# First splits of a product made in the block ahead, output stored tile by tile, attention pairs interleaved

## The diff under test

- The first weight piece of fourteen more products is split in the block ahead: ab_uv, ab_out, down0, cv_out, down1, b_qk, lora, rkv0, rkv1, ff1_0, c_qk, d_qk, ff1_1 and ff2_1. In five of them (ab_out, down0, cv_out, down1, ff2_1) the left operand's first share is split there too, into buffers of its own.
- The output is stored tile by tile in the last product's block.
- In the windowed attention one context pair follows every second latent pair.
- The scan writes to a new buffer y, and k of the second half is loaded in the scan's block. The block of down1 uses the gain and bias rows' buffers that the first stack holds already.

```diff
-    def hi_early(self, act, host):
+    def hi_early(self, act, host, x=None):
...
         self.wait_for_slot(act, p)
+        if x is not None:
+            self.nc.scalar.copy(x[1], x[0])
         self.nc.scalar.copy(hi, raw).then_inc(self.hi_made, 1)
...
-    def lo_early(self, dve, host):
+    def lo_early(self, dve, host, x=None):
...
         dve.wait_ge(self.hi_made, p + 1)
+        if x is not None:
+            self.nc.vector.tensor_tensor(x[2], x[0], x[1].bitcast(F32), ALU.subtract)
...
+        def pair(self, p):
+            slot = weights.slot[self.first + p]
+            if self.ahead and (p == 0 or slot == PIECES):
+                return [x[:] for x in self.ahead]
+            return self.hi[:, slot], self.lo[:, slot]
...
                         nc.scalar.activation(root[:, tiles[0]:tiles[-1] + 1], stats[:, tiles[0]:tiles[-1] + 1], ACT.Sqrt).then_inc(squared, 1)
+                        weights.hi_early(act, host)
                         act.wait_ge(chained, 1)
...
                             nc.vector.tensor_scalar(hn[:, t, :], src[:, t, :], root[:, t:t + 1], None, ALU.mult).then_inc(normed, 1)
+                    weights.lo_early(dve, host)
...
                                 if g + 1 < G:
                                     weights.hi(act)
+                                else:
+                                    act.wait_ge(multiplied, 2)
+                                    weights.hi_early(act, down, left.share(0))
...
                                 if g + 1 < G:
                                     weights.lo(dve)
+                                else:
+                                    weights.lo_early(dve, down, left.share(0))
...
                             dve.wait_ge(pool_done, g + 1)
+                        weights.lo_early(dve, "ab_out", left.share(0))
...
+                        act.wait_ge(copied, 2)
+                        weights.hi_early(act, "ab_out", left.share(0))
                         for g in range(4):
                             act.wait_ge(pool_mm, g + 1)
...
                             nc.vector.tensor_tensor(zc[:, j, :], zc[:, j, :], inv[:], ALU.mult).then_inc(normed, 1)
+                        weights.lo_early(dve, "cv_out", left.share(0))
...
+                            if j == 2:
+                                act.wait_ge(applied, 2)
+                                weights.hi_early(act, "cv_out", left.share(0))
...
+                    if store:
+                        for i, t in enumerate(tiles):
+                            sp.wait_ge(added, i + 1)
+                            sp.dma_start(out_dram[0, (t - CTX_T) * P:(t - CTX_T + 1) * P, :], resid[:, t, :]).then_inc(stored, 16)
+                        sp.wait_ge(stored, 16 * T)
...
+                                elif left.ahead:
+                                    act.wait_ge(hidden_squared, 2)
+                                    weights.hi_early(act, down, left.share(0))
...
+                            if left.ahead:
+                                weights.lo_early(dve, down, left.share(0))
...
-        pairs = [(job, j) for job in jobs for j in range(4)]
+        short = [(job, j) for job in jobs for j in range(4) if not job[1]]
+        pairs = []
+        for job in jobs:
+            for j in range(4):
+                if job[1]:
+                    pairs.append((job, j))
+                    if short and j % 2:
+                        pairs.append(short.pop(0))
...
                         act.wait_ge(weights.piece_used, first + j + 1)
                         if j >= 2:
                             act.wait_ge(shifted, j - 1)
+                        if j == J - 1 and then is not None:
+                            weights.hi_early(act, then)
...
+                        if j == J - 1 and then is not None:
+                            weights.lo_early(dve, then)
                         p = raw[:, j % 2, :]
                         dve.wait_ge(copied, 2 * j + 2)
...
+                    if k_next is not None:
+                        sp.dma_start(flat_of(k_next), parked_rkv[:, 2 * TOK:4 * TOK]).then_inc(k_loaded, 16)
+                        sp.wait_ge(k_loaded, 16)
...
-        with stage():
-            with nc.Block() as block:
-                @block.sync
-                def _(sp):
-                    sp.dma_start(out_dram[0].rearrange("(t p) d -> p t d", p=P), resid[:, CTX_T:TOK_T, :]).then_inc(stored, 16)
-                    sp.wait_ge(stored, 16)
```

More of the change, by code:

```diff
@@ L549, in build, with __init__, ring @@
     class LeftOperand:
-        def __init__(self, host, source, n_tok):
+        def __init__(self, host, source, n_tok, ahead=True):
             self.source = source
             self.plan = [(k0 + at) for k0, nk, _, _ in dict(MAIN)[host] for at in range(0, nk, 2)]
-            slots = PIECES + (host in THIRD_SLOT)
-            self.hi = sb("left_hi", [P, slots, 2, n_tok], F32R)
-            self.lo = sb("left_lo", [P, slots, 2, n_tok], F32R)
             self.first = weights.first_piece[host]
+            self.n_tok = n_tok
+            self.ahead = [sb(f"left_ahead_{x}", [P, 2, n_tok], F32R) for x in ("hi", "lo")] if ahead else None
+        def ring(self):
+            slots = PIECES if self.ahead else PIECES + (weights.slot[self.first + len(self.plan) - 1] == PIECES)
+            self.hi = sb("left_hi", [P, slots, 2, self.n_tok], F32R)
+            self.lo = sb("left_lo", [P, slots, 2, self.n_tok], F32R)
+            return self
+        def pair(self, p):
[3 more added lines that the diff above has]
+            return self.hi[:, slot], self.lo[:, slot]
         def share(self, p):
-            k = self.plan[p]
-            slot = weights.slot[self.first + p]
-            return self.source(k), self.hi[:, slot], self.lo[:, slot]
+            return self.source(self.plan[p]), *self.pair(p)
         def __call__(self, p, kk, i):
-            slot = weights.slot[self.first + p]
+            hi, lo = self.pair(p)
             cols = slice(i * P, (i + 1) * P)
-            return self.hi[:, slot, kk, cols], self.lo[:, slot, kk, cols]
+            return hi[:, kk, cols], lo[:, kk, cols]
     def setup_stage():
@@ L740, in _, with out_product_ln_stage @@
                         last.then_inc(mm_done, 1)
-    def out_product_ln_stage(name, source, g_row, b_row, gate):
+    def out_product_ln_stage(name, left, g_row, b_row, gate, affine):
         tiles = list(range(CTX_T, TOK_T))
@@ L748, in out_product_ln_stage @@
         with stage():
-            left = LeftOperand(name, source, SEQ)
-            lng, lnb = sb("ln_gain", [P, D]), sb("ln_bias", [P, D])
+            left.ring()
+            lng, lnb = affine
             gated = sb("gated", [P, 2, BANK])
@@ L833, in _, with out_product_ln_features_stage @@
                         nc.gpsimd.tensor_tensor(resid[:, t, :], resid[:, t, :], lnb[:], ALU.add).then_inc(biased, 1)
-    def out_product_ln_features_stage(name, x, g_row, b_row, gate, following, hT, affine, first_host):
+    def out_product_ln_features_stage(name, x, left, g_row, b_row, gate, following, hT, affine, first_host):
         mod = mods[following]
@@ L852, in out_product_ln_features_stage @@
         with stage():
-            left = LeftOperand(name, lambda k: x[:, k:k + 2, :], SEQ)
+            left.ring()
             gated = sb("gated", [P, 2, BANK])
@@ L1028, in ffn1_stages @@
             act_T = sb("ffn_hidden", [P, FK, SEQ])
+            down = f"down{layer}"
+            left = LeftOperand(down, lambda k: act_T[:, k:k + 2, :], SEQ)
             with stage():
@@ L1084, in _ @@
                             side_sums(dve, up)
-            out_stage(f"down{layer}", act_T, f"ffn_ln_g{layer}", f"ffn_ln_b{layer}")
+            out_stage(down, act_T, left, f"ffn_ln_g{layer}", f"ffn_ln_b{layer}")
     lat_tiles = list(range(CTX_T, TOK_T))
@@ L1171, in _ @@
                         side_sums(dve, "ab_uv", "ab_z")
+            left = LeftOperand("ab_out", lambda k: mixT[:, k:k + 2, :], SEQ)
             with stage():
@@ L1241, in sgu_pool_mixer @@
             dump("mixT", mixT[:])
-            out_stage("ab_out", mixT, "mix_ln_g0", "mix_ln_b0")
+            out_stage("ab_out", mixT, left, "mix_ln_g0", "mix_ln_b0")
     def conformer_mixer(hT, affine, out_stage):
@@ L1247, in conformer_mixer @@
             zc = sb("conv_out", [P, DK, SEQ])
+            left = LeftOperand("cv_out", lambda k: zc[:, k:k + 2, :], SEQ)
             with stage():
@@ L1407, in _ @@
                                                  scale=cols[:, 0, j:j + 1]).then_inc(applied, 1)
-            out_stage("cv_out", zc, "mix_ln_g1", "mix_ln_b1")
+                            if j == 2:
+                                act.wait_ge(applied, 2)
+                                weights.hi_early(act, "cv_out", left.share(0))
+            out_stage("cv_out", zc, left, "mix_ln_g1", "mix_ln_b1")
     all_tiles = list(range(TOK_T))
@@ L1435, in out_product_rms_stage @@
             product = sb("product", [P, T, D])
```

(56 more changed lines are left out.)

27 lines of the change are left out of this document (13 added, 14 removed).

## What the kernel has to compute

```python
# first stack, layer i
y = mixer(x * (1 + scale) + shift)            # i = 0: gated spatial mixing + pooling, i = 1: conformer convolution
x = layer_norm(ALPHA * x + (1 + gate) * y)
y = (gelu(g) * v) @ w_down                    # g, v = split(depthwise_conv(h @ w_up))
x = layer_norm(ALPHA * x + (1 + gate) * y)

# second stack, layer i
u = rms_norm(h, g) * (1 + scale) + shift
p = u @ w_in                                  # i = 0: RWKV-7 scan | windowed attention with sink
o = concat(first_half(p), second_half(p)) @ w_out   # i = 1: neighbourhood attention | global attention
h = h + gate * rms_norm(o, g_post)
h = h + gate * rms_norm(square(relu(modulated(h) @ w_ff1)) @ w_ff2, g_post_ff)
```

## Baseline

| | |
|---|---|
| time, median of three (lowest, highest) | 3851.96 us (3849.61, 3855.06) |
| profiled execution | 3844.36 us, span 3842.6 us |
| mean granted clock of TensorE | 0.92 |
| TensorE busy | 3218.4 us (84%) |
| VectorE busy | 2260.3 us (59%) |
| ScalarE busy | 1297.2 us (34%) |
| TensorE idle until VectorE's weight_lo, token products L511 | 96.0 us in 13 waits |
| the same, feature products L412 | 55.6 us in 11 waits |
| output transfer, 2048 KB | issued at 3835.10 us |

### Profiler output for the unedited kernel

The page is one execution under the profiler, slowest core; times in us unless marked ns, Lnnn a source line. Parts: engine busy times, 40 slices in busy tenths (PEclk is TensorE's granted clock), DMA queues, the critical chain, the costliest instruction groups (busy, mean ns, idle before and its releaser), DMA issues. The chain is left out here.

```text
span 3842.6 us, 62307 instructions
## 1 busy us (share of the span) xinstructions
PE 3218.4 (84%) x26174; PEld 2603.4 (68%) x26174; DVE 2260.3 (59%) x3957; ACT 1297.2 (34%) x2197; POOL 114.0 (3%) x160
## 2 busy tenths in 40 slices
PE   6679999976999958975764766999998889869998
PEld 5468877644887747743753755888786677658786
DVE  7578866686787556767455455454333646663344
ACT  1233334324333332144423325122233326542243
POOL 0000000200000000000101100000000000000000
PEclk9889999988999979977997988999999899979999
DMA  7335452102334212310000012222112232022221
GB/s 283 103 123 180 173 166 105 68 22 61 122 143 139 88 49 107 123 51 20 5 21 29 5 48 88 97 102 110 67 65 88 99 122 78 1 82 94 83 103 55
DMA packets 64375, 342.38 MB, mean 89 GB/s; under 512 B 15200, under 2 KB 16736, under 8 KB 28384
## 3 DMA queue, kind: packets, MB, share of 16 engines
q1 hardware_dynamic: 61856, 330.75, 24.5%
q0 software_dynamic: 2240, 7.64, 0.6%
HBM read 327.58 MB, written 10.79 MB: 88 GB/s over the span
## 5 line engine op out<-in xcount | busy, mean ns | idle before, releaser
L263 DVE TENSOR_TENSOR weight_lo<-weight_ring,weight_hi 128x1024 fp32r<-128x1024 f32 x355 | 437.1, 1234 | 170.6 <-ACT weight_hi L248 165.4
L248 ACT CAST weight_hi<-weight_ring 128x1024 fp32r<-128x1024 f32 x355 | 369.2, 1043 | 153.3 <-PE banks L414 63.0
L412 PE MATMUL banks<-hT_hi.1,weight_hi 128*128 128x512 f32 x864 | 348.8, 404 | 24.1 <-PEq L376 22.8
L414 PE MATMUL banks<-hT_hi.1,weight_lo 128*128 128x512 f32 x864 | 342.7, 397 | 0.0
L413 PE MATMUL banks<-hT_lo.1,weight_hi 128*128 128x512 f32 x864 | 342.6, 397 | 0.0
L412 PEld LDWEIGHTS banks<-hT_hi.1,weight_hi 128*128 128x128 f32 x864 | 164.3, 190 | 64.1 <-issue 26.1
L413 PEld LDWEIGHTS banks<-hT_lo.1,weight_hi 128*128 128x128 f32 x864 | 164.4, 190 | 38.0 <-issue 1.4
L414 PEld LDWEIGHTS banks<-hT_hi.1,weight_lo 128*128 128x128 f32 x864 | 163.9, 190 | 38.4
L412 PE MATMUL banks<-hT_hi.3,weight_hi 128*128 128x512 f32 (+1 forms) x512 | 175.4, 343 | 10.4 <-DVE weight_lo L263 10.4
L414 PE MATMUL banks<-hT_hi.3,weight_lo 128*128 128x512 f32 (+1 forms) x512 | 174.2, 340 | 0.0
L413 PE MATMUL banks<-hT_lo.3,weight_hi 128*128 128x512 f32 (+1 forms) x512 | 174.2, 340 | 0.0
(11 more groups left out here) (645 smaller groups left out, 7786.0 us busy)
## 6 DMA issues: line engine op xcount, KB each, us to landing
weight_ring<-ff SPq DMA_DIRECT2D x64, 1024.0 KB, 4.8
weight_ring<-ada SPq DMA_DIRECT2D x48, 1024.0 KB, 4.8
weight_ring<-up SPq DMA_DIRECT2D x44, 1024.0 KB, 4.8
weight_ring<-ada_ffn SPq DMA_DIRECT2D x24, 1024.0 KB, 4.9
weight_ring<-down SPq DMA_DIRECT2D x20, 1024.0 KB, 4.8
first_blocks.1<-ada_mix SPq DMA_DIRECT2D x12, 1024.0 KB, 16.0
weight_ring<-ada_mix SPq DMA_DIRECT2D x12, 1024.0 KB, 4.9
weight_ring<-cv_in SPq DMA_DIRECT2D x8, 1024.0 KB, 4.8
```

Of the source, the lines that this page charges most:

```text
L248: self.nc.scalar.copy(hi, raw).then_inc(self.hi_made, 1)
L263: self.nc.vector.tensor_tensor(lo, raw, hi.bitcast(F32), ALU.subtract).then_inc(self.lo_made, 1)
L412: nc.tensor.matmul(out, w_hi, x_hi, start=first, stop=False)
L414: return nc.tensor.matmul(out, w_lo, x_hi, start=False, stop=last)
```

## Timing with the edit

The edit saved 1.2% of the run time.

The changed kernel takes 3805.34 us (median of four runs, 3803.02 to 3810.49) against 3851.51 us of the kernel before on the same chip: ratio 0.9883, 95% interval 0.9871 to 0.9894, so 45 us less (41 to 50). The profiled execution after has a span of 3801.2 us, 41.4 less than the one before.

What follows compares the result with a forecast made beforehand. It took the kernel as mostly split-precision matrix products, TensorE busy 84% of the span but idle at block starts. Terms 19 + 16 + 6 + 5 + 4 + 8 = 58 us off 3852 gave 3794; predicted 3795 us, range 3775 to 3816.

Steps and rivals of the forecast that it cites:

- The five starts with both splits: ab_out, both down products, cv_out, last ff2: 4.5 us saved in each of three, 3.5 and 2.5 in two; 19 us together.
- all of the 4.5 us: Last down product: time from ScalarE's first splitting at 3640.19 to the first product at 3644.71, saved where both splits move ahead.
- The nine starts with the weight split: Nine products losing the weight split alone: 2.4 us each at most, 1.3 where the copy precedes evacuations; 16 us.
- The clock: After the long pause the clock is at 0.58 over 3646 to 3650; about 2 us in each of three stages, 6 us.
- with a pause of 2.5 us instead of 7 it should stay up: At product starts, the shorter pause keeps TensorE's clock up, worth about 2 us in each of three stages.
- The mixed pairs: Windowed attention: the slow clock period still comes, but mixing context and latent pairs uses VectorE's idle half; 8 us.
- The load of k: Between two halves it holds VectorE for 6.08 us, of which a bare block border remains; 5 us gained.
- the output: Goes out in four parts behind the four additions, leaving a quarter of a 7.5 us transfer after the last; 4 us.
- The way to a slower kernel: Copies end fourteen blocks as much later as next ones start earlier; latent pairs cost 20 us net; about 3863 us, chance 0.04.

## Afterwards

### Why the prediction was right in direction and range, and where its terms were not

The time forecast was 3795 us (3775 to 3816), a gain of 58 us; it came out at 3805.34 us, a gain of 45 us (41 to 50). The range held because it was wide: the terms for the clock and for the mixed pairs were too large, and a lengthening of the scans was not in it. The main cause of the gain is the splitting of the first weight piece, and in five products of the first left share, in the block ahead: with all fourteen put back into their own blocks the kernel took 3838.44 us, and TensorE's waits for VectorE's weight_lo were again 97.1 and 55.3 us, where the kernel before has 96.0 and 55.6; with the early splits alone it took 3826.37 us. They are 27 to 30 of the 45 us.

- **The five starts with both splits, forecast 19 us, were 16.3.** The prediction said that in three of them, which it did not name, ScalarE and VectorE were waiting for TensorE anyway, so that all of the 4.5 us go. Taken for the two down products and the last ff2, it held for down0 (pause 8.3 to 3.8 us). It failed for down1 (8.3 to 6.0) and the last ff2 (7.0 to 4.7), where VectorE's two subtractions, 2.4 us, end the block later. In the last ff2 VectorE did wait 4.9 us, but the subtractions were written behind the last square; moved ahead of it, the pause fell by a further 2.3 us. In the block ahead of down1 VectorE works without a wait from 1204.7 to 1213.9 us, in side sums and then the last convolution steps with the subtractions among them, so there they have no hole to go into; this is read from the trace and was not tried. ab_out gave 4.5 and cv_out 2.7 us, against 3.5 and 2.5 taken for two starts.
- **The nine starts with the weight split, forecast 16 us, were 15.9, or 13.5 with what the inserted casts cost ahead of the transposes (0.6 us in each of four blocks).** Eight gave 1.1 to 3.0 us, about what was taken; rkv0 lost 1.35 us. Its first work is a set of rotation products that need no weight piece, while the early cast and subtraction hold up the last evacuation and shift of the block ahead. With this one split put back the pause shrank from 6.47 to 5.12 us, and TensorE waited for nothing inside rkv0 in either kernel.
- **The clock, forecast 6 us, gave nothing that can be told from its own wander.** The step "with a pause of 2.5 us instead of 7 it should stay up" failed in both halves: the pauses of the two down products and the last ff2 became 3.8, 6.0 and 4.7 us, and a shorter one did not keep the clock up either. With the pause cut from 7.0 to 4.7 us the granted clock was 0.50 (1.2 GHz) from 1.3 to 3.3 us after the last product's start, and with the two subtractions moved ahead and a pause of 2.5 us it was 1.00 during the pause, then 0.78, then 0.50. The lead of the changed kernel at the same product changed by +0.5, -0.5 and +0.6 us within down0, down1 and the last ff2, and by -1.2 in cv_out. Behind the same pause of 4.7 us the clock over the first six microseconds was 0.72 in the changed kernel and 0.50 in four other traces, where the kernel before had 0.61 behind 7.0 us. The Trainium skill (TensorE: Matmul & The Clock Gate, "HAM oscillation — how this bites in real kernels") has a TensorE that sits idle too long between matmuls lose its clock. The traces do not show a short pause to be safe: behind 2.5 us the clock was at 0.50, and behind 1.9 us, ahead of d_qk, it stayed at 1.00 in the changed kernel and fell to 0.51 with the subtractions moved.
- **The mixed pairs, forecast 8 us, gave 4.0 in their block.** With the context pairs first the block took 115.4 us, mixed 111.3, VectorE's work being 82 us in both. The mechanism held in part. VectorE's idle half was used: in ten microseconds of the slow stretch it was busy 4.8 tenths before and 6.0 in the mixed order. But the slow period also shrank, from about 46 to 30 us, which the prediction did not have; what share of the 4 us each gave is open. The size was taken too large: only the slow stretch could give, and over 60 us at full clock the mixed order fills the engines less than the latent pairs alone did: VectorE 8.5 tenths against 9.1, TensorE 9.0 against 9.3. What it is worth in the whole time is known only to several microseconds: with the pairs unmixed the median was 3811.42 us.
- **The load of k, forecast 5 us, gave 5.1** (VectorE's wait 6.08 to 0.99 us), **and the output, forecast 4, gave 4.8**, by the distance from the last product to the end, 17.0 to 12.2 us.
- **Not foreseen:** the two scans, whose work is the same, took 355.2 us before and 359.5 after. This takes 4 us off the profiled gain.

The way to a slower kernel had two parts. That the inserted work ends each block as much later as the next starts earlier was real in one block of fourteen (ahead of rkv0) and half real in two (ahead of down1 and the last ff2). That latent pairs moved into the slow clock would cost 20 us more than they give did not come: their block became 4 us shorter.

### What to carry to other kernels

Work moved into the block ahead is free only where its engine has a hole there: look for the engine's wait in the last steps of that block and put the work in front of that wait, not behind the last instruction; where the engine has no wait left, only the other engine's part is gained. Ask too what the next block's first work needs: a piece made early for a block that starts with something else only delays it. Do not add microseconds for the clock because a pause gets shorter: here the clock behind one and the same pause differed from trace to trace. And a gain of 4 us in a kernel of 3800 us whose runs lie up to 16 us apart is seen in the pauses of the trace, not in the time.

### What the runs showed of the hardware that was not expected

TensorE's clock fell behind a pause of only 2.5 us, and it fell after the products had begun again: 1.00 in the pause, 0.78 over the two microseconds in which they start, 0.50 over the next two. A pause of 1.9 us ahead of d_qk went either way. In the changed kernel the clock stayed up:

```profile
3079.00:3081.00 2.00, 2.00 (x11) 1.60 (x10) 1.90 (x4) 0.00 (x0) 0.00 (x0) 1.00 0.55 229
```

and in the kernel with the last two subtractions moved, at the same product behind the same pause, it fell:

```profile
3076.00:3078.00 2.00, 2.00 (x6) 1.62 (x5) 1.96 (x4) 0.00 (x0) 0.00 (x0) 0.51 0.50 209
```

Of the six profiles with this pause it stayed up in three and fell in three, and two of them are of one program, one each way; what decides is open.

The scans, with the same instructions in every kernel (only the buffer of their result differs), took between 355.2 us (before) and 367.3 us (the changed kernel with the context pairs first) together. The waits of TensorE in them that end by nothing the profile shows ("issue"), in the kernel before:

```profile
PE banks L2642 <- issue: 19.2, 27, 1.2
...
PE banks L2634 <- issue: 15.8, 17, 1.6
...
PE banks L2694 <- issue: 7.2, 10, 1.2
...
PE banks L2707 <- issue: 1.8, 3, 0.7
```

and, for the same lines, with the context pairs first:

```profile
PE banks L2693 <- issue: 23.5, 28, 1.3
...
PE banks L2685 <- issue: 18.8, 21, 1.7
...
PE banks L2745 <- issue: 9.5, 12, 1.6
...
PE banks L2758 <- issue: 2.5, 5, 0.7
```

They add up to 44.0 us in 57 stalls and 54.3 us in 66, which is 10.3 of the 12.1 us between the scans. The traces show where they stand. In the first scan of the kernel before TensorE runs 5952 products, each with a weight load, while 46 transfers of 16 KB bring instructions in on one queue:

```profile
q8 instruction: 46, 0.75, 1.8%
```

That is one transfer for about 259 instructions. Of the 53 distances between one stall (of over 0.25 us) and the next within a scan, 51 lie within three of a multiple of 127.4 products, which with their weight loads are 255 instructions; with the context pairs first it is 61 of 63. So the stalls stand where one such block of instructions ends and the next begins, and not every border has one. The Trainium skill (Runtime: NRT & Kernel Launch, "Instruction fetch mechanics") has each engine's instructions streamed in blocks of 256, the crossing mostly hidden. The spacing agrees with the blocks; but the crossings are hidden only in part here, where the stalls take 44 to 54 us of 355 to 367. What sets how many of them stall stays open: two executions of one program differed by 2.0 us in one scan and 0.6 in the other, and the sums were 365 to 367 us in three profiles with the pairs unmixed (two of them of one program), 359.5 to 363.4 in four with them mixed, but 355.2 in the kernel before, where they are unmixed as well.
